# First layer's norm on a transposed copy of the input, its keys and values unsplit by feature pairs, the residual's buffer lent to the conditioning

### What does this kernel compute?

```python
cond = silu(c)
mod = (cond @ w_ada[l] + b_ada[l])[:, None, :]                # 12,288 numbers for a layer
sh1, sc1, g1, sh2, sc2, g2 = split(mod, 6, axis=-1)
h = rmsnorm(x, norm_g[l, 0]) * (1.0 + sc1) + sh1
proj = h @ w_in[l]                                            # 3,608 columns
u, q, kc, vc, ksl, vsl, kwn, vwn, gl = split(proj, pts, axis=-1)
a_out, o_out = pool_mixer(u, ...), nsa_mixer(q, kc, vc, ksl, vsl, kwn, vwn, gl, ...)
x = x + g1 * (concatenate([a_out, o_out], axis=-1) @ w_out[l])
h2 = rmsnorm(x, norm_g[l, 1]) * (1.0 + sc2) + sh2
gate, up = split(h2 @ w_gate_up[l], 2, axis=-1)
x = x + g2 * ((silu(gate) * up) @ w_down[l])
```

### What does the change do?

The input comes a second time from the host, turned (features on partitions, 16 x 256 columns), and lands in the residual's buffer x. In the first layer ScalarE squares it, TensorE sums the squares over the partitions with a matrix of ones, VectorE makes the reciprocal root as a row of 256 and scales the turned input by it in place, and ScalarE applies scale and shift in place. TensorE multiplies the first 12 tiles straight from their buffers by that, in fp32, one product in place of three, a pair of feature blocks (2 x 128) at a time for all three chunks; those tiles are not split, and the first split tile is 12. The conditioning's first 64 pieces are grouped by pairs instead of fours. h_hi and h_lo are still made, for the tiles behind. From tile 12 to tile 33 the residual's buffer serves as four more buffers of the conditioning; at tile 33 the input is loaded there in its plain layout, ahead of its first use at tile 38. ROOM is drawn up anew. Cut to its core:

```diff
-RAW_AFTER = {1: 6, 2: 10, 3: 18}
+UNSPLIT = half_of(T_Q0[0])
+RAW_AFTER = {1: 6, 2: 8, 3: 14}
...
+    groups = [AdaGroup(0, v, 2 * i, 2) for i in range(8) for v in (SH1, SC1)]
...
-ROOM = ({10: 3, 11: 1, 12: 6, 15: 6, 17: 5, 19: 4, 21: 1, 23: 2, 24: 1, 25: 2, 26: 1, 27: 1, 28: 3, 29: 2, 30: 3}
-        | {t: 3 for t in ATT_SPLIT if t >= 31} | {34: 2, 38: 2},
+ROOM = ({10: 3, 11: 3, 12: 3, 15: 5, 17: 4, 19: 5, 21: 2, 23: 1, 24: 2, 25: 3, 26: 2, 27: 1, 28: 2, 29: 3, 30: 3,
+         31: 4, 33: 4, 34: 4, 35: 2, 36: 3, 38: 3, 39: 4, 40: 2, 41: 3, 42: 2, 43: 3, 44: 2}
+        | {t: 3 for t in range(45, T_MLP)},
         {10: 1, 11: 1, 12: 3, 15: 3, 17: 3, 19: 3, 21: 1, 23: 1, 24: 2, 25: 2, 26: 1, 27: 2, 28: 3, 29: 3, 30: 3})
...
+RING, X_RING, LATE_RING = (0, 1, 2), (0, 1, 2, 11, 12, 13, 14), (3, 4, 5, 7, 0, 1, 2, 6, 8)
+X_FROM, X_TO, LATE_FROM = 12, 33, 45
...
+        ada_buf += [x[:, tok, i * ADA_K:(i + 1) * ADA_K] for tok in range(TOKS) for i in range(2)]
         assert len(ada_buf) == ADA_SLOTS
+        xT = x[:].rearrange("p q d -> p (q d)").rearrange("p (k t) -> p k t", k=KT)
...
-            sp.dma_start(x[:], x_in.rearrange("(q p) d -> p q d", p=P)).then_inc(x_landed.sem, 16)
+            sp.dma_start(x[:].rearrange("p q d -> p (q d)"), x_turned).then_inc(turned_landed.sem, 16)
...
-                if n >= 4:
+                if 4 <= n < 4 + T_Q0[0]:
+                    sp.wait_ge(gemm_done.sem, gemm_done.start + 4 * (n - 3))
+                elif n >= 4:
                     sp.wait_ge(raw_free[s].sem, n // 4)
                 sp.dma_start(raw[s][:, 0:cols], flat[n, :, 0:cols]).then_inc(raw_landed[s].sem, 16)
...
+                    if layer == 0 and t == X_FROM:
+                        pool.wait_ge(gemm_done.sem, gemm_done.start + 4 * X_FROM)
+                        pool.wait_ge(h_ready.sem, 8)
+                        for q in X_NEW:
+                            load_ada(q)
                     for q in ADA_SUMS.get((layer, t), ()):
                         if ADA_NEXT.get(q) is not None:
                             load_ada(ADA_NEXT[q])
...
+                    if layer == 0 and t == X_TO:
+                        pool.wait_ge(ada_summed.sem, X_LAST + 1)
+                        for tok in range(TOKS):
+                            pool.dma_start(x[:, tok, :], x_in[tok * P:(tok + 1) * P, :]).then_inc(x_landed.sem, 16)
...
+            def first_squares():
+                for i in range(8):
+                    pe.wait_ge(squared.sem, i + 1)
+                    for k in range(2):
+                        mm = pe.matmul(bank_a.tile[:, 0:T], ones, bufb[:, i % 2, k * T:(k + 1) * T],
+                                       start=(i == 0 and k == 0), stop=(i == 7 and k == 1))
+                    if i < 7:
+                        mm.then_inc(squares_summed.sem, 1)
+                    else:
+                        mm.then_inc(bank_a.full.sem, 4)
+            def first_chunks(chunks):
+                for p in range(8):
+                    for i, banks in enumerate(chunks):
+                        t = T_KV + KV_CHUNKS * (p // 2) + i
+                        if p % 2 == 0:
+                            loaded(t)
+                        if p == 7 and i == 2:
+                            kv_turn(0)
+                        for tok in range(TOKS):
+                            bank, free, value = banks[tok]
+                            if p == 0:
+                                pe.wait_ge(free, value)
+                            for k in range(2 * p, 2 * p + 2):
+                                if i == 0 and tok == 0:
+                                    pe.wait_ge(first_h.sem, k + 1)
+                                mm = pe.matmul(bank[:], xT[:, k, tok * P:(tok + 1) * P],
+                                               raw[t % 4][:, k % 4 * COLS:(k % 4 + 1) * COLS],
+                                               start=(k == 0), stop=(k == KT - 1))
+                            if p % 2 == 1:
+                                mm.then_inc(gemm_done.sem, 3 if tok == 0 else 1)
+                pe.wait_ge(h_ready.sem, 8)
...
+            pe.sem_inc(bank_b.full.sem, 4)
+            pe.sem_inc(bank_b.free.sem, 4)
+            for s in range(4):
+                pe.sem_inc(raw_free[s].sem, T_Q0[0] // 4)
...
-                norm(1, T_KV, (chunk(C_KV), chunk(C_KV + 1), window_chunk()))
+                chunks = (chunk(C_KV), chunk(C_KV + 1), window_chunk())
+                if layer == 0:
+                    first_squares()
+                    first_chunks(chunks)
+                else:
+                    norm(1, T_KV, chunks)
...
+            def first_norm():
+                act.wait_ge(turned_landed.sem, 16)
+                for i in range(8):
+                    if i >= 2:
+                        act.wait_ge(squares_summed.sem, i - 1)
+                    act.activation(bufb[:, i % 2, :], xT[:, 2 * i:2 * i + 2, :].rearrange("p k t -> p (k t)"),
+                                   ACT.Square).then_inc(squared.sem, 1)
+                for p in range(8):
+                    act.wait_ge(first_staged.sem, p // 2 + 1)
+                    act.wait_ge(scale_ready.sem, p + 1)
+                    for k in (2 * p, 2 * p + 1):
+                        act.activation(xT[:, k, :], xT[:, k, :], ACT.Identity, bias=mod[:, 0, k:k + 1],
+                                       scale=mod[:, 1, k:k + 1]).then_inc(first_h.sem, 1)
+                    act.wait_ge(first_h.sem, 2 * p + 2)
+                    act.activation(h_hi[:, 2 * p:2 * p + 2, :].rearrange("p k t -> p (k t)"),
+                                   xT[:, 2 * p:2 * p + 2, :].rearrange("p k t -> p (k t)"), ACT.Copy)\
+                        .then_inc(norm_hi.sem, 1)
+                act.sem_inc(norm_staged.sem, 8)
+                act.sem_inc(hi_ready.sem, UNSPLIT)
+                split_hi(T_Q0[0], 0)
+                split_hi(T_Q0[0], 1)
...
-            act.wait_ge(x_landed.sem, 16)
-            for n in range(4):
-                for tok in range(TOKS):
-                    i = 2 * n + tok
-                    if i >= 2:
-                        act.wait_ge(squared.sem, i - 1)
-                    act.activation(h_hi[:, 8 + 2 * tok:10 + 2 * tok, :].rearrange("p k t -> p (k t)"),
-                                   x[:, tok, n * 512:(n + 1) * 512], ACT.Square,
-                                   accum_out=ssq[:, tok, n:n + 1]).then_inc(squared.sem, 1)
-            split_hi(0, 0)
-            split_hi(0, 1)
...
-                    if first and j % 2 == 0:
-                        g = j // 2
-                        q, tiles = 2 * GROUP * g, (0, 1) if g == 0 else (3 * g - 1, 3 * g, 3 * g + 1)
-                        ada_sums(range(q + (8 if g == 0 else 0), q + 10))
-                        for i, t in enumerate(tiles):
-                            split_lo(t0 + t, 0)
-                            split_lo(t0 + t, 1)
-                            ada_sums(range(q + 10 + 2 * i, q + (16 if t == tiles[-1] else 12 + 2 * i)))
...
+            def first_norm():
+                def staged(g):
+                    four = xT[:, 4 * g:4 * g + 4, :]
+                    dve.tensor_tensor(four, four, root_row.unsqueeze(1).to_broadcast([P, 4, T]), ALU.mult)\
+                        .then_inc(first_staged.sem, 1)
+                def low(p):
+                    dve.wait_ge(norm_hi.sem, p + 1)
+                    pair = slice(2 * p, 2 * p + 2)
+                    dve.tensor_tensor(h_lo[:, pair, :].rearrange("p k t -> p (k t)"),
+                                      xT[:, pair, :].rearrange("p k t -> p (k t)"),
+                                      h_hi[:, pair, :].rearrange("p k t -> p (k t)").bitcast(F32), ALU.subtract)\
+                        .then_inc(h_ready.sem, 1)
+                root_row, guess, err = bufa[:, 0, 0:T], bufa[:, 0, T:2 * T], bufa[:, 1, 0:T]
+                ada_sums(range(4))
+                dve.wait_ge(bank_a.full.sem, 4)
+                dve.tensor_scalar(root_row, bank_a.tile[:, 0:T], 1.0 / D, EPS, ALU.mult, ALU.add)\
+                    .then_inc(bank_a.free.sem, 4)
+                dve.wait_ge(bank_a.free.sem, bank_a.free.at(here, 4))
+                inverse_root(root_row, guess, err, rs_ready)
+                dve.wait_ge(rs_ready.sem, 1)
+                staged(0)
+                ada_sums(range(4, GROUP))
+                for p in range(1, 8):
+                    ada_sums(range(GROUP * p, GROUP * p + 4))
+                    if p < 4:
+                        staged(p)
+                    ada_sums(range(GROUP * p + 4, GROUP * p + GROUP))
+                    low(p - 1)
+                low(7)
+                dve.sem_inc(lo_ready.sem, UNSPLIT)
+                split_lo(T_Q0[0], 0)
+                split_lo(T_Q0[0], 1)
...
+                    if m == 0 and tok == 0 and here.layer == 0:
+                        dve.wait_ge(x_landed.sem, 32)
...
+    x_turned = f["x"].reshape(T, KT, P).transpose(2, 1, 0).reshape(P, KT * T)
```

(123 more changed lines are left out.)

### What did one profiled run look like?

One profiled execution on the slowest core, in us unless ns is written; L12 is line 12 of the kernel. 1 busy time (PEld: TensorE's weight loads), 2 busy tenths in 40 slices (PEclk: granted clock), 3 DMA queues, 4 the chain that ended last, 5 costly groups with the idle time before them and its releaser, 6 DMA issues.

```text
span 2317.9 us, 26305 instructions
## 1 busy us (share of the span) xinstructions
PE 2161.1 (93%) x9820; PEld 1769.8 (76%) x9820; DVE 1618.1 (70%) x2330; ACT 1027.1 (44%) x1528; POOL 203.7 (9%) x388
## 2 busy tenths in 40 slices
PE   2687999879999999999998999998999999999999
PEld 2465777668888888888886878787888888888887
DVE  6876878958767788788785687465975545555555
ACT  3342454364434444443445445546443444444343
POOL 3201111201101111111100011000100000000000
PEclk9898999989999999999998999999999999999999
DMA  9968677948858888888873685444975555555554
GB/s 398 398 231 312 236 259 275 397 181 331 322 196 310 314 323 322 313 315 321 317 279 133 239 300 205 163 166 146 355 272 197 184 198 185 196 185 197 187 194 146
DMA packets 110493, 590.71 MB, mean 255 GB/s; under 512 B 12448, under 2 KB 13088, under 8 KB 63904
## 3 DMA queue, kind: packets, MB, share of 16 engines
q1 hardware_dynamic: 54640, 386.56, 45.3%
q0 software_dynamic: 55296, 201.35, 23.0%
q10 hardware_dynamic: 432, 1.13, 0.1%
HBM read 586.89 MB, written 2.10 MB: 254 GB/s over the span
## 4 chain that ended last, share of the span: by engine, by line
PE 81%; DVE 8%; DMA 5%; issue 3%; ACT 2%; POOL 0%; SPq 0%; DVEq 0%; ACTq 0%; POOLq 0%
PE ps L513 25%; PE ps L518 25%; PE ps L517 25%; DVE w_lo L1251 3%; DMA raw<-stream 2%; DMA ada<-w_ada 2%; DVE ada L1275 2%; PE ps L816 1%; DVE qT L1275 1%; PE ps L713 1%; PE ps L681 1%; DMA qT<-w_ada 1%; ACT w_hi L911 1%; PE ps L756 1%; PE ps L767 1%
## 5 line engine op out<-in xcount | busy, mean ns | idle before, releaser
L1251 DVE TENSOR_TENSOR w_lo<-raw,w_hi 128x1024 fp32r<-128x1024 f32 x704 | 846.6, 1222 | 397.7 <-ACT w_hi L911 397.4
L911 ACT ACTIVATE w_hi<-raw 128x1024 fp32r<-128x1024 f32 x704 | 734.4, 1057 | 749.1 <-PE ps L518 656.6
L513 PE MATMUL ps<-w_hi,h_hi 128*128 128x512 f32 x1920 | 776.9, 405 | 32.1 <-DVE w_lo L1251 22.4
L518 PE MATMUL ps<-w_hi,h_lo 128*128 128x512 f32 x1920 | 757.5, 395 | 0.0
L517 PE MATMUL ps<-w_lo,h_hi 128*128 128x512 f32 x1920 | 757.3, 394 | 0.0
L513 PEld LDWEIGHTS ps<-w_hi,h_hi 128*128 128x128 f32 x1920 | 367.2, 191 | 116.5 <-issue 21.8
L517 PEld LDWEIGHTS ps<-w_lo,h_hi 128*128 128x128 f32 x1920 | 367.1, 191 | 79.7 <-issue 5.3
L518 PEld LDWEIGHTS ps<-w_hi,h_lo 128*128 128x128 f32 x1920 | 366.0, 191 | 78.6
L513 PE MATMUL ps<-w_hi,a_hi 128*128 128x512 f32 x896 | 358.3, 400 | 8.0 <-ACT w_hi L911 4.2
L517 PE MATMUL ps<-w_lo,a_hi 128*128 128x512 f32 x896 | 350.8, 392 | 0.0
L518 PE MATMUL ps<-w_hi,a_lo 128*128 128x512 f32 x896 | 350.6, 391 | 0.0
(11 more groups left out here) (172 smaller groups left out, 1303.2 us busy)
## 6 DMA issues: line engine op xcount, KB each, us to landing
raw<-stream SPq DMA_DIRECT2D x360, 1024.0 KB, 4.9
ada<-w_ada POOLq DMA_DIRECT2D x217, 512.0 KB, 5.7
qT<-w_ada POOLq DMA_DIRECT2D x53, 512.0 KB, 6.3
kT<-w_ada POOLq DMA_DIRECT2D x26, 512.0 KB, 6.6
val<-w_ada POOLq DMA_DIRECT2D x26, 512.0 KB, 6.8
uc<-w_ada POOLq DMA_DIRECT2D x26, 512.0 KB, 6.6
pT<-w_ada POOLq DMA_DIRECT2D x26, 512.0 KB, 6.7
gate<-w_ada POOLq DMA_DIRECT2D x10, 512.0 KB, 14.1
```

The lines of the kernel that those rows point to most:

```text
L513: mm = pe.matmul(bank[:], xh, whi[s][:, k, :], start=begin, stop=False)
L518: mm = pe.matmul(bank[:], xl, whi[s][:, k, :], start=False, stop=end)
L911: act.activation(whi[h % 4][:].rearrange("p k c -> p (k c)"), raw[t % 4][:, a * 1024:(a + 1) * 1024], ACT.Copy).then_inc(hi_ready.sem, 1)
L1251: dve.tensor_tensor(wlo[h % 4][:].rearrange("p k c -> p (k c)"), raw[t % 4][:, a * 1024:(a + 1) * 1024], whi[h % 4][:].rearrange("p k c -> ...
```

### What were the times without the change?

| | before |
|---|---|
| median of 3 runs | 2326.34 us |
| profiled execution: its time, its span | 2319.7 us, 2317.9 us |
| TensorE busy (matmul) | 2161.1 us, 93% |
| VectorE busy | 1618.1 us, 70% |
| ScalarE busy | 1027.1 us, 44% |
| HBM read over the span | 586.89 MB, 254 GB/s |

### What did the forecast say?

The prediction took VectorE to bound the first stage before and the transfers after; 26 us there plus 10 us behind it, less 3 us for the second load and later sums, made 33 us: 2293 us, range 2279 to 2310.

### Faster or slower?

Run time went down by 1.5%.

The changed kernel takes 2291.47 us (median of 4 runs, 2284.42 to 2293.66) against 2326.24 us for the kernel before (median of 4 runs): a ratio of 0.9845, 95% interval 0.9819 to 0.987. The profiled execution's span is 2288.1 us, 29.8 us less.

What follows compares the result with a forecast made beforehand.

Steps and rivals of the forecast that it cites:

- VectorE sets the pace of the first stage before, and the transfers do so after: Keys and values of the first layer: VectorE binds until 154.9 us before the change; afterwards transfers bind at 413 GB/s.
- VectorE would end 18 us earlier, and the transfers are done at 121 us: First stage: 24 low halves (29 us) leave VectorE, some work is added; 49.8 MB at 413 GB/s take 121 us.
- An unsplit product of 512 columns takes 0.43 us, the last pair 5 us, and the stage ends near 129 us, 26 us earlier: End of first stage: one 0.43 us product replaces three at 0.23 us; the last pair's 12 products take 5 us.
- Behind the stage 10 us are given back: After keys and values: splitting the first tile ahead and four more buffers in the residual save 10 us of chain waits.
- The 11.15 us taken for the price: Behind the first stage: the chain's longest wait for a conditioning piece from a ring of three buffers, 11.15 us.
- The total, 2293 us: Whole kernel: 33 us saved, giving 2293 us, range 2279 to 2310; chance of faster 0.89.
- 3 us for the second load of the input and for sums moved later: Whole program: a cost of 3 us taken off the gain for loading the input twice and for later sums.
- The other side: unsplit products at half the clock end the stage near 190 us: First stage: products at 1.7 us, 20 us for each of eight pairs, time 2360 us; chance of slower 0.06.

### Why the total was right and two of its terms were not

The main cause of the measured 35 us has two parts. The larger lies behind the first stage (the keys and values): there VectorE, which sums the pieces of the conditioning weights, hardly waits for pieces any more, 2.8 us in place of 20.6 us between 140 and 245 us. With the loan of the residual's buffer and the new order of sums both taken back VectorE waited 18.9 us there and the kernel took 2311.94 us instead of 2291.47, so these two are worth some 20 us. The smaller lies in the first stage, whose tiles VectorE no longer splits: this stage's part alone, without loan and new order, was 11.2 us under the kernel before, by its own comparison, and with the tiles split again, and loan, order and turned input kept, the kernel took 2303.69 us, 12.2 us more than changed. All of these are uncertain by some 5 us.

- *VectorE sets the pace of the first stage before, and the transfers do so after.* Right in the main. VectorE's waits for pieces rose from 2.2 to 17.3 us. With the tiles split again the last scale was ready at 136.1 us, as before (135.8); with 6.3 MB of weights left out it was ready at 116.1 us instead of 129.7, and the time fell by 16.5 us. But VectorE was not alone before: 12.9 us of the stage it waited for ScalarE's high halves of the input, and the transfers already ran at 411 to 413 GB/s until 100 us.
- *VectorE would end 18 us earlier, and the transfers are done at 121 us.* A little short for the transfers, which bind: the last piece landed at 125.8 us, and two more sums and the scale made it 129.7. By then some 50.7 MB had moved (48.3 MB by the stretches up to 120 us, the rest at 414 GB/s), where 49.8 MB at a steady 413 GB/s had been forecast; the first two stretches ran at 373 and 389 GB/s. The Trainium skill ("DMA: Bandwidth & Descriptors", Measured) gives 425 GB/s for one core with transfers of 16 MB. The 412 to 415 GB/s of the stretches from 40 to 120 us, in pieces of 0.5 MB and tiles of 1 MB, are close to it.
- *An unsplit product of 512 columns takes 0.43 us, the last pair 5 us, and the stage ends near 129 us, 26 us earlier.* This step failed. The row it rested on, two entries with 0.86 us in the chain (L767), was one product and not two: the page of the changed kernel counts 192 instructions for 96 products, at 0.43 us each. A product takes 0.86 us, more than three fp32r products at 0.23 us (0.69 us). The Trainium skill ("FP8 and Floating Point Precision", TensorE Precision Notes) says that true FP32 makes four passes through the array. The trace fits that, if an fp32r product is one pass: 0.86 us is 3.7 times 0.23. The last pair took 12.8 us, since it also began at half the clock, and the stage ended at 144.3 us: 11 us earlier than before, not 26. Of the 15 us between, 8 are the last pair's and 5 those by which the transfers ended later.
- *Behind the stage 10 us are given back.* Too little. The 11.15 us taken for the price are one piece's time from issue to landing, not a wait of VectorE: with the loan pieces of 11.01 and 12.97 us still stand in the chain, and VectorE waits 2.8 us. What had to be summed are VectorE's waits for pieces, ten of them, 20.6 us; loan and new order together gave 20.5 us.
- *The total, 2293 us.* It came within 2 us of the 2291.47 measured, and that is luck: 15 us too much for the first stage were made up by 10 us too little behind it and by smaller terms.
- *3 us for the second load of the input and for sums moved later.* Not measured by itself. The lead is 31.8 us at the second norm and 29.8 us at the end.
- *The other side: unsplit products at half the clock end the stage near 190 us.* It did not come. At 0.86 us a pair needs 10.3 us at the full clock, and at half of it the 20 us that this rival took; but the granted clock was 0.83 to 1.00 between 40 and 120 us, and TensorE stood 26.6 us waiting for ScalarE's pairs.

The turned input by itself gave little: with it, and the tiles split as before, the last scale was ready no earlier than before, and the stage ended at 152.3 us instead of 154.9.

### What carries over to other kernels?

Before a row of the chain is divided by its count, count that group's instructions against the products in the code: an fp32 product is two entries, and here it cost more on TensorE than the three fp32r products it replaced. It paid all the same, because VectorE and not TensorE set the pace, and only until the transfers did. Where an engine waits several times for pieces from a short ring, sum that engine's waits over the stage, and not the times of its transfers: 20.6 us of waits stood against a gain of some 20 us. Four more buffers alone gave 18.0 us, another order of the sums alone 11.0 us, and both together 20.5 us, hardly more than the buffers.

### What was not expected of the hardware?

While the transfers run at 412 to 415 GB/s a piece of 0.5 MB takes 18 to 19 us from issue to landing (18.81, 18.48 and 19.41 us in the chain); with 6.3 MB of weights left out the last of them took 15.69 us. So eleven buffers did not keep VectorE from waiting 17.3 us for pieces. And the last pair of the stage cost more than its work: TensorE, idle for 4.5 us ahead of it, was granted 0.50 in the first 4 us, and products that take 10.3 us at the full clock took 12.8 us. That the idle time brought the clock down is read from this order alone; no run set it apart.
